# A triangular inverse by block doubling: 64x64 products on the two diagonal blocks in place of 128x128 products

## The diff under test

For levels 0 to 5 only the two diagonal blocks of 64x64 of each matrix can be non-zero. The change keeps them side by side: rows 0 to 63 hold the upper block, rows 64 to 127 the lower one, in 64 columns a head, 256 for four heads. Each product of 128x128 becomes two of 64x64, one in rows and columns 0 to 63 of the array and one in 64 to 127, in turn. Masks, copies and transposes of these levels have 256 columns. VectorE copies the two blocks of the matrix into the new buffer AC and zeroes a block of the inverse's home XT, once a pair and direction; at the end of level 5 ScalarE puts the two blocks into XT with two copies.

```diff
@@ -54,6 +54,8 @@
         u = (p // (2 * b) == f // (2 * b)) & (p % (2 * b) < b) & (f % (2 * b) >= b)
         m[C_LEV[0] + n] = u
         m[C_LEV[1] + n] = u.T
+    for c in range(C_LEV[0], N_CONST):
+        m[c, 64:, 0:64] = m[c, 0:64, 0:64]
     return np.ascontiguousarray(m.transpose(1, 0, 2))
 
 
@@ -409,7 +411,12 @@
                  2: [(0, n) for n in range(8, 12)], 3: [(2, n) for n in range(4)]}
         XT = {(d, t): part_of(*homes[t][2 * d]) for t in homes for d in range(2)}
         QD = {(d, t): part_of(*homes[t][2 * d + 1]) for t in homes for d in range(2)}
-        AT, XI, P1S = ([part_of(1, 2 * n + d) for d in range(2)] for n in range(3))
+        def half_of(s, n, k):
+
+            return by_head(SLOTS[:, s, 512 * n + 256 * k:512 * n + 256 * k + 256])
+
+        AT = [part_of(1, d) for d in range(2)]
+        XI, XC, P1S, AC = ([half_of(1, n + d, k) for d in range(2)] for n, k in ((2, 0), (2, 1), (4, 0), (4, 1)))
         AQ = ARG.rearrange("p n c -> p (n c)")[:, 0:256].rearrange("p (h v) -> p h v", h=HEADS)
         FIRST = (slice(0, 64), slice(64, P))
         THEN = (slice(64, P), slice(0, 64))
@@ -422,7 +429,11 @@
 
             return 7 * j + 8 if j + 1 < TILES and d == 0 else 7 * j + 7
 
-        CM = [[part_of(1, 6 + 2 * d + n) for n in range(2)] for d in range(2)]
+        CM = [[half_of(1, 6 + 2 * d + n, 0) for n in range(2)] for d in range(2)]
+
+        def blocks(b):
+
+            return by_head(b[:, 0:256])
         RVW = [part_of(1, 11), by_head(BCF[:, 1536:2048])]
         VN = [by_head(BCF[:, 1024:1536]), part_of(1, 10)]
         WQ = [part_of(1, 8 + d) for d in range(2)]
@@ -431,7 +442,7 @@
         NBETA = zf[:, 0:40]
 
         def mask(c):
-            return CST[:, c, :].unsqueeze(1).to_broadcast([P, HEADS, P])
+            return CST[:, c, 0:64].unsqueeze(1).to_broadcast([P, HEADS, 64])
 
         YO = [Z[:, 9216:9728], Z[:, 9728:10240]]
         BC2 = Z[:, 5120:9216].rearrange("p (r c) -> p r c", r=4)
@@ -967,7 +978,7 @@
                 pool.wait_ge(dl_at[d], j + 1)
                 if j:
                     pool.wait_ge(dl_p1[d], 6 * j - 2)
-                pool.tensor_tensor(CM[d][0], AT[d], mask(C_LEV[d]), ALU.mult).then_inc(dl_cm[d], 1)
+                pool.tensor_tensor(CM[d][0], AC[d], mask(C_LEV[d]), ALU.mult).then_inc(dl_cm[d], 1)
 
             def level_mask(j, n, d):
 
@@ -975,7 +986,7 @@
                     pool.wait_ge(dl_p2[d], inverse_started(j, d))
                 elif j or n > 2:
                     pool.wait_ge(dl_p1[d], 6 * j + n - 2)
-                pool.tensor_tensor(CM[d][n % 2], AT[d], mask(C_LEV[d] + n), ALU.mult).then_inc(dl_cm[d], 1)
+                pool.tensor_tensor(CM[d][n % 2], AC[d], mask(C_LEV[d] + n), ALU.mult).then_inc(dl_cm[d], 1)
 
             def weighted_values(d, s):
                 pool.wait_ge(dl_vn[d], s + 1)
@@ -1343,15 +1354,21 @@
             def first_product(j, n, d):
                 act.wait_ge(dl_p1[d], 6 * j + n)
                 if n < 6:
-                    act.activation(P1S[d], by_head(PS[:, 2 * d, :]), ACT.Copy).then_inc(dl_p1s[d], 1)
+                    act.activation(P1S[d], blocks(PS[:, 2 * d, :]), ACT.Copy).then_inc(dl_p1s[d], 1)
                 else:
-                    act.activation(P1S[d][THEN[d], :, 0:64], by_head(PS[THEN[d], 2 * d, :])[:, :, 0:64], ACT.Copy)\
+                    act.activation(P1S[d][THEN[d]], by_head(PS[THEN[d], 2 * d, :])[:, :, 0:64], ACT.Copy)\
                         .then_inc(dl_p1s[d], 1)
 
             def inverse_out(j, n, d):
 
                 act.wait_ge(dl_x[d], 6 * j + n + 1)
-                act.activation(XT[d, PAIRS[j]], by_head(PS[:, 2 * d + 1, :]), ACT.Copy).then_inc(dl_xs[d], 1)
+                x = blocks(PS[:, 2 * d + 1, :])
+                if n < 5:
+                    act.activation(XC[d], x, ACT.Copy).then_inc(dl_xs[d], 1)
+                else:
+                    for g in (FIRST[d], THEN[d]):
+                        i = act.activation(XT[d, PAIRS[j]][g, :, g], x[g], ACT.Copy)
+                    i.then_inc(dl_xs[d], 1)
 
             def last_block_out(j, d):
                 act.wait_ge(dl_p2[d], inverse_ended(j, d))
@@ -1755,6 +1772,10 @@
                 for h in range(HEADS):
                     i = stt(AT[d][:, h, :], QD[d, t][:, h, :], v4(NBETA)[:, d, s, h:h + 1], PS[:, 4, h * P:(h + 1) * P],
                             ALU.mult, ALU.mult)
+                done(i)
+                dve.memset(XT[d, t][THEN[d], :, FIRST[d]], 0.0)
+                for g in FIRST:
+                    i = dve.tensor_copy(AC[d][g], AT[d][g, :, g])
                 done(i, dl_at[d])
 
             def decayed_queries(j, d):
@@ -1771,12 +1792,12 @@
             def turned(j, n, d):
 
                 dve.wait_ge(dl_p2[d], 7 * j + n + 1 if n else inverse_started(j, d))
-                x = by_head(PS[:, 2 * d + 1, :])
+                x = blocks(PS[:, 2 * d + 1, :])
                 if n < 5:
                     done(dve.transpose(XI[d], x), dl_x[d])
                 else:
                     a, b = ((0, 32), (96, 64))[d]
-                    done(dve.transpose(XI[d][b:b + 32, :, a:a + 32], x[a:a + 32, :, b:b + 32]), dl_x[d])
+                    done(dve.transpose(XI[d][b:b + 32, :, a % 64:a % 64 + 32], x[a:a + 32, :, b % 64:b % 64 + 32]), dl_x[d])
 
             def rest_of_values(d, s):
 
@@ -2533,9 +2554,11 @@
 
                 pe.wait_ge(dl_cm[d], 6 * j + 1)
                 at_least(dl_xs[d], max(0, 7 * j - 1))
-                b = PS[:, 2 * d + 1, :]
-                pe.matmul(by_head(b), MB[:, 0, :], MB[:, 0, :].unsqueeze(1).to_broadcast([P, HEADS, P]), start=True, stop=False)
-                pe.matmul(by_head(b), ident, CM[d][0], start=False, stop=True).then_inc(dl_p2[d], 1)
+                b = blocks(PS[:, 2 * d + 1, :])
+                for g in FIRST:
+                    pe.matmul(b[g], MB[g, 0, g], MB[g, 0, g].unsqueeze(1).to_broadcast([64, HEADS, 64]), start=True, stop=False,
+                              skip_group_check=True)
+                pe.matmul(b, ident, CM[d][0], start=False, stop=True, skip_group_check=True).then_inc(dl_p2[d], 1)
 
             def first_product(j, n, d):
                 pe.wait_ge(dl_x[d], 6 * j + n)
@@ -2543,11 +2566,14 @@
                 if n == 1:
                     at_least(dl_xs[d], 7 * j)
                 if n < 6:
-                    i = mm4(PS[:, 2 * d, :], CM[d][n % 2], XI[d])
+                    o = blocks(PS[:, 2 * d, :])
+                    for h in range(HEADS):
+                        for g in FIRST:
+                            i = pe.matmul(o[g, h, :], CM[d][n % 2][g, h, :], XI[d][g, h, :], start=True, stop=True)
                 else:
                     f, g = FIRST[d], THEN[d]
                     for h in range(HEADS):
-                        i = pe.matmul(PS[g, 2 * d, h * P:h * P + 64], AQ[f, h, :], XI[d][f, h, f], start=True, stop=True)
+                        i = pe.matmul(PS[g, 2 * d, h * P:h * P + 64], AQ[f, h, :], XI[d][f, h, :], start=True, stop=True)
                 i.then_inc(dl_p1[d], 1)
 
             def second_product(j, n, d):
@@ -2555,13 +2581,15 @@
                 pe.wait_ge(dl_p1s[d], 6 * j + n)
                 pe.wait_ge(dl_xs[d], 7 * j + n)
                 if n < 6:
+                    o = blocks(PS[:, 2 * d + 1, :])
                     for h in range(HEADS):
-                        i = pe.matmul(PS[:, 2 * d + 1, h * P:(h + 1) * P], P1S[d][:, h, :], x[:, h, :], start=False,
-                                      stop=(h == HEADS - 1), skip_group_check=True)
+                        for g in FIRST:
+                            i = pe.matmul(o[g, h, :], P1S[d][g, h, :], XC[d][g, h, :], start=False, stop=(h == HEADS - 1),
+                                          skip_group_check=True)
                 else:
                     f, g = FIRST[d], THEN[d]
                     for h in range(HEADS):
-                        i = pe.matmul(PS[f, 2 * d, h * P + 64:(h + 1) * P], P1S[d][g, h, 0:64], x[g, h, g], start=True, stop=True)
+                        i = pe.matmul(PS[f, 2 * d, h * P + 64:(h + 1) * P], P1S[d][g, h, :], x[g, h, g], start=True, stop=True)
                 i.then_inc(dl_p2[d], 1)
 
             keys_by_keys(0)
```

## The computation

```python
CHUNK_B = 64
def step(s, xs):                                   # one chunk, one direction, all heads
    qj, kj, vj, gj, bj = xs
    G = jnp.cumsum(gj, axis=-1)
    decay = jnp.exp(jnp.where(tri, G[..., :, None] - G[..., None, :], -jnp.inf))
    kb = kj * bj[..., None]
    a_mat = jnp.where(strict, jnp.einsum('bhik,bhjk->bhij', kb, kj) * decay, 0.0)
    rhs = jnp.concatenate([vj * bj[..., None], kb * jnp.exp(G)[..., None]], axis=-1)
    sol = lax.linalg.triangular_solve(eye + a_mat, rhs, left_side=True, lower=True)
    v_new = sol[..., :dv] - jnp.einsum('bhlk,bhkv->bhlv', sol[..., dv:], s)
    o = (jnp.einsum('bhlk,bhkv->bhlv', qj * jnp.exp(G)[..., None], s)
         + jnp.einsum('bhij,bhjv->bhiv', jnp.einsum('bhik,bhjk->bhij', qj, kj) * decay, v_new))
    ...
```

## Baseline

| | |
|---|---|
| time, median of 3 runs | 1665.8 us (1662.81 to 1666.11) |
| profiled execution's own time | 1663.6 us |
| its span | 1661.7 us |
| mean granted TensorE clock | 0.944 |
| TensorE (PE) busy | 1455.4 us, 88% |
| VectorE (DVE) busy | 730.6 us, 44% |
| ScalarE (ACT) busy | 456.8 us, 27% |
| GpSimd (POOL) busy | 307.5 us, 19% |

### One profiled run, no edit

The page is one execution under the profiler, slowest core; times in us unless marked ns, Lnnn a source line. Parts: engine busy times, 40 slices in busy tenths (PEclk is TensorE's granted clock), DMA queues, the critical chain, the costliest instruction groups (busy, mean ns, idle before and its releaser), DMA issues. The chain is left out here.

```text
span 1661.7 us, 18795 instructions
## 1 busy us (share of the span) xinstructions
PE 1455.4 (88%) x6920; PEld 863.3 (52%) x6920; DVE 730.6 (44%) x1384; ACT 456.8 (27%) x1012; POOL 307.5 (19%) x458
## 2 busy tenths in 40 slices
PE   4999879999999997984999958998999957999970
PEld 1564764666588985442445424435665433544430
DVE  0101477227645456654432235124655973423228
ACT  0411210134354541121222215106664021222211
POOL 1100110000254442001433211000000002533210
PEclk8999999999999998996999978998999987999995
DMA  9343102431100013356899767464004064999854
GB/s 323 123 152 129 75 1 65 151 103 51 51 2 14 1 51 142 131 215 223 314 362 370 289 244 238 152 195 110 2 1 152 1 240 146 365 365 367 300 201 179
DMA packets 108439, 273.99 MB, mean 165 GB/s; under 512 B 19440, under 2 KB 21700, under 8 KB 102204
## 3 DMA queue, kind: packets, MB, share of 16 engines
q1 hardware_dynamic: 91004, 211.67, 35.9%
q0 software_dynamic: 16096, 57.85, 9.5%
q10 hardware_dynamic: 1248, 3.28, 0.5%
HBM read 244.65 MB, written 28.12 MB: 164 GB/s over the span
## 5 line engine op out<-in xcount | busy, mean ns | idle before, releaser
L2721 PE MATMUL PS<-SLOTS,Z 128*128 128x512 f32 x576 | 259.1, 604 | 4.2 <-ACT Z L1440 4.2
L2721 PEld LDWEIGHTS PS<-SLOTS,Z 128*128 128x128 f32 x576 | 109.1, 194 | 131.3 <-issue 130.8
L2289 PE MATMUL PS<-HT,SLOTS 128*128 128x320 f32 x640 | 174.9, 434 | 0.0
L2289 PEld LDWEIGHTS PS<-HT,SLOTS 128*128 128x128 f32 x640 | 121.0, 190 | 54.7 <-issue 5.7
L2740 PE MATMUL PS<-SLOTS,Z 128*128 128x512 f32 x288 | 130.1, 595 | 4.6 <-ACT Z L1455 2.6
L2796 PE MATMUL PS<-SLOTS,HT 128*128 128x512 f32 x240 | 107.8, 606 | 4.1 <-ACT HT L1202 4.1
L1050 POOL TENSOR_TENSOR SMALL<-SMALL 128x1 f32<-128x1 f32 x142 | 58.0, 408 | 284.2 <-DVE Z L2078 152.3
L2303 PE MATMUL PS<-SLOTS,HT 128*128 128x512 f32 x240 | 104.4, 594 | 1.8 <-DVE Z L1674 1.1
L2078 DVE TENSOR_TENSOR Z<-Z 128x1024 f32<-128x1024 f32 x36 | 44.1, 1226 | 124.3 <-ACT Z L1455 116.2
L2065 DVE TENSOR_TENSOR Z<-Z,PS 128x256 f32<-128x256 f32 x36 | 15.2, 421 | 172.1 <-ACT Z L1446 172.1
L2740 PEld LDWEIGHTS PS<-SLOTS,Z 128*128 128x128 f32 x288 | 52.3, 191 | 57.6 <-issue 51.6
(11 more groups left out here) (424 smaller groups left out, 2278.5 us busy)
## 6 DMA issues: line engine op xcount, KB each, us to landing
SLOTS<-in_w_mod SPq DMA_DIRECT2D x23, 2048.0 KB
SLOTS<-in_w_gate SPq DMA_DIRECT2D x36, 1024.0 KB
SLOTS<-in_w_up SPq DMA_DIRECT2D x36, 1024.0 KB
SLOTS<-in_w_down SPq DMA_DIRECT2D x36, 1024.0 KB
SLOTS<-in_w_in_even SPq DMA_DIRECT2D x8, 2048.0 KB
Z<-expert_rows SPq DMA_DIRECT2D x20, 512.0 KB, 8.8
SLOTS<-in_w_qkv_odd SPq DMA_DIRECT2D x6, 1024.0 KB
h_rows<-Z POOLq DMA_DIRECT2D x10, 512.0 KB, 11.0
```

The costliest lines, as they stand in the source:

```text
L2289: i = pe.matmul(b[:, 0:320], w[:, k, m * P:(m + 1) * P], HT[:, k, 320 * h:320 * h + 320], start=(k == 0), stop=(k == KT - 1))
L2721: x = pe.matmul(PS[:, 2 + u, :].rearrange("p (m c) -> p m c", m=2), XGT[:, u, k, :], w[:, :, k, :], start=(k == 0), stop=(k == KT - 1))
```

## Forecast, written ahead of the run

The prediction took TensorE to bound the kernel in the inversion stage; 45 us from the level products plus 5 from the opening product, less 18 for chains and waits and 3 for VectorE, left 29 us: 1637 us, range 1622 to 1654.

## On the chip

Run time went down by 1.6%.

The changed kernel takes 1636.6 us (median; 1635.2 to 1638.7), the one before 1664.3 us in the same runs: a ratio of 0.9837, 95% interval 0.9826 to 0.9849, about 27 us less (27.7 between the medians). The profiled executions took 1638.65 and 1663.6 us, and their spans differ by 24.9 us (1661.7 and 1636.8).

A forecast was written before the change was run, and what follows sets the result against it.

The forecast's parts named there:

- TensorE as the bound: Inversion stage: TensorE bounds the kernel where the change acts, busy 47.10 us in a stretch of 50 at granted clock 1.00.
- The price of a pass: Level products: a 64-column pass in one quarter takes 61 ns; 1600 one after another need 98 us, so nothing is won.
- The ratio of 0.58: Level products: 74 ns a 128-column pass where two array halves alternate, against 124 to 133, ratio applied to the levels.
- The 57 us: Products of the five block levels: the 1600 passes take 57 us at the ratio of 0.58, 45 us less.
- The way to the other side: Level products: quarters don't overlap, each change costs 76 ns; 122 us, 20 us more, time about 1682 us; slower: chance 0.05.
- this chain: Each level: product, copy, product, transpose last some 2.4 us; with growing waits for state updates, 18 us taken off the gain.
- 45 + 5 = 50 us off TensorE: Inversion stage: 45 us saved on the level products plus about 5 us on the opening product.
- 18 + 3 = 21 us given back: Inversion stage: 18 us for level chains and state-update waits, 3 us for new VectorE zeroing and copies.
- The opening product: First product of each inverse: its columns halve, so 10.2 us become about 5.
- The added work on VectorE: Pair boundaries: the new zeroing and block copies on VectorE cost 3 us of the gain.
- Carried to the end: Work behind the stage starts when its slots come free, so the 29 us gain should carry to the end, 1637 us.

## Afterwards

### Why the prediction was right

**The cause.** The change saves about 27 us (1664.3 to 1636.6 us, ratio 0.9837). In the inversions TensorE was busy 155.5 of 162.8 us, and it now does the products of levels 1 to 5 in 0.62 of the time, 1.18 us in the place of 1.89 for both directions, because passes of 64 columns in two quarters of the array overlap: in turn they begin 29 ns apart, in one quarter 58. And the copies, transposes and masks between the products became short enough to follow. With the quarters in turn but copies, transposes and masks of 512 columns the kernel took 1649.7 us; with buffers of 256 columns but the quarters one after the other, which leaves about half of the overlap, it took 1650.0 us; each is about half of the gain. With the quarters one after the other and wide buffers it took 1660.5 us, ratio 0.9980. Full overlap and narrow buffers together bring all of it.

**TensorE as the bound: right.** The prediction held that TensorE bounds the stage at the full clock, from 47.1 busy us in 50. The trace after has 1600 passes busy 59.1 us where 57 were forecast, and TensorE busy for 117.3 of 138.0 us: it still sets most of the length, but with 20.7 us of waits it is no longer alone.

**The price of a pass: right in the main.** The prediction took a pass of 64 columns in one quarter as 61 ns, a line's busy time over its count, and held that without overlap nothing would be won. Such passes begin 58 ns apart, the rest being the end of each short group, and two of them are 116 ns against 118 for a pass of 128 columns. No run kept the passes short with no overlap at all, so the second half is read from this pitch and not from a time. The ratio of 0.58 lent from a line that alternates two halves of the array was measured as 0.62 (2 x 37 / 118): 37 and not 29 ns since the start of each product and the gap to the next are in it. The 57 us were a slip as well, since 0.58 of 102 us is 59.

The Trainium skill, TensorEngine Tiling (Array Packing), Tiling Modes, says that different tiles of the array can load weights and multiply in parallel. The trace agrees: within a product two passes begin in 58 ns where one quarter alone begins one, the "Up to 2×" of that page's Theoretical Speedup.

**The way to the other side: it did not come.** The prediction's strongest rival was that quarters don't overlap and each change of quarter makes a pass cost 76 ns. In turn, with a change at every product of a head, the mean is 37 ns. (20 us more would have been 1686 us, not the 1682 stated.)

**Why the overlap alone brings half: the copies.** With the quarters in turn and wide buffers a product still takes 1.17 us, yet a level without other work takes 3.44 us and not 2.48, because TensorE waits 10.3 us in the stage for the 717 ns transpose and 2.4 us for the 600 ns copy. With the quarters one after the other and wide buffers the level takes 3.71 us against 3.90 before; 7.0 us in the stage are such waits, and some 3 us more are lost to a lower granted clock (an estimate from 8 busy us at about 0.58). The prediction named this chain as a limit on the gain and let copies and transposes halve without a price of their own; that about half of the gain hangs on this halving it did not say.

The Trainium skill, TensorEngine Tiling (Array Packing), Performance Considerations, warns that tiling speeds up TensorE and not the emptying of PSUM. The trace agrees: these 10.3 us are waits for a transpose that reads PSUM.

**The sum: both terms too large, and luck in the end time.** Forecast were 45 + 5 = 50 us off TensorE and 18 + 3 = 21 us given back, 29 us net. Measured in the stage are 38.2 us off TensorE's busy time and 13.4 us more idle time, 24.8 us net. Of the 50, the 45 were too many because the lines' busy times (102 us for the levels before) count the overlapping ends of neighbouring lines twice, 50 products of 1.89 us being 94.5 us, and by the slip of 2 us; products of 1.18 us take 59 us, so that 35.5 us are saved. The opening product gave 3.2 us (10.2 to 7.0) and not 5. The waits that grew are those foreseen: for the transpose (0.3 to 5.1 us), and for the state chain between the products (from 2.4 to 4.7 and from 2.6 to 4.0 us). The two errors, 12 and 8 us, go opposite ways, so that 1637 us against a measured 1636.6 is in part luck.

**The added work on VectorE: about as charged, not settled.** The zeroing and block copies are 8 us of VectorE in all, charged with 3. With the copies left out for four of five pairs, the stage was 1.8 us shorter in one trace, 1.4 of them waits for the first mask, and the time the same within 3 us. Doing all of it twice cost 11 us: the waits for the first masks grew from 1.7 to 8.5 us, and the granted clock of the stage fell from 0.99 to 0.92. So the work lies mostly in slack as it stands, and more of it would not.

**Carried to the end: right.** The prediction held that the gain reaches the end, since the work behind the stage starts when its slots come free. What follows the stage took 1046.1 us before and 1045.8 us after.

### What to carry to other kernels

When a block-diagonal product is cut into quarters of the array, halve what empties and refills its buffers too: here the quarters in turn with wide buffers, and narrow buffers with half of the overlap, gave about half of the gain each, and half of the overlap with wide buffers 0.2%. Whether passes overlap is read from their starts in the trace and not from their order in the program: an order meant to keep the quarters apart left half of the overlap, and the mean of 45 ns that came of it is the price of neither case. And read both sides of a stage's balance, busy and idle time: a forecast can hit the end time with two terms that are off by 8 and 12 us in opposite directions.

### What the runs showed of the hardware that was not expected

Passes of 64x64 in f32 begin 58 ns apart in one quarter, half of the 118 ns of a 128x128 pass. With two quarters in turn two passes begin in these 58 ns, a factor of 2 within a product, although both write the same PSUM bank, each in its own 64 partitions. With the passes of one quarter ahead of the other's in the program, those of the second still begin before the first are through, and about half of this is kept.

TensorE's granted clock, 1.00 through the stage before, dipped in the changed kernel after a wait of 2.33 us for the decayed queries:

```profile
452.00:510.00 58.00, 48.73 (x877) 41.38 (x876) 32.20 (x78) 27.06 (x78) 24.12 (x34) 1.00 0.04 12
510.00:514.00 4.00, 3.75 (x26) 3.55 (x28) 0.00 (x0) 0.00 (x0) 0.00 (x0) 0.59 0.00 0
514.00:591.00 77.00, 64.97 (x1209) 57.08 (x1205) 40.59 (x107) 35.63 (x107) 24.21 (x32) 1.00 0.01 2
```

```profile
510.25 3.29 PE L2485 MATMUL PS<-BC,Z 128*128 128x128 f32 x16 [2.33 <-DVE SLOTS L1784]
569.97 2.02 PE L2485 MATMUL PS<-BC,Z 128*128 128x128 f32 x16 [2.33 <-DVE SLOTS L1784]
```

For most of the 4 us from 510 us the engine ran at the lower of its two levels, 1.2 GHz, and the 16 passes after the wait took 3.29 us. The same 16 passes after the same wait of 2.33 us two pairs later, at 569.97 us, took 2.02 us with the clock at 1.00. The dip cost some 1.3 us here, and in the run with the added work twice TensorE was busy 6 us longer with the same work. The length of the wait alone does not decide it: with the quarters one after the other and wide buffers the clock was at 0.57 from 517 to 521 us, behind a wait of 1.41 us, and with the quarters in turn and wide buffers three waits of 1.7 us left it at 1.00. What does stays open.
